# Moving the sum of two scan directions and its gate product behind the next head's conv in a gated recurrent mixer

### Which function is being tuned?

```python
def rglru_direction(xc, h0, wa, ba, wx, bx, lam, reverse):
    r = sigmoid(einsum('blhi,hij->blhj', xh, wa) + ba)
    i = sigmoid(einsum('blhi,hij->blhj', xh, wx) + bx)
    log_a = -LRU_C * r * softplus(-lam)
    a = exp(log_a)
    u = sqrt(-expm1(2.0 * log_a)) * (i * xc)
    a_cum, h = lax.associative_scan(_lin_combine, (a, u), reverse=reverse, axis=1)
    h = h + a_cum * h0[:, None, :]
...
    y_l = hf + hb                                   # sum of the two directions
    y_s = gelu(u) * (einsum(w_s, layernorm(gelu(v))) + b_s)
    y = concatenate([y_l * silu(ga), y_s * silu(gb)], axis=-1)
    out = rmsnorm(x + g_x * (y @ w_out), final_g)   # 2048 tokens x 1024
```

### What was edited?

In the loop over heads, the sum and `y` of head h-1 no longer stand between the scans and the weighted inputs of head h, but behind the conv and the cast for head h+1. The first `gg` of head h moves from ahead of the third conv piece to behind `y`. In the last pass (h = 7) the sum and `y` of head 6 keep their place.

```diff
                     dve_u(e, s - 1)
                     dve_scan(e, s - 2)
                     dve_scan(e, s - 1)
-                    dve_sum(e, h - 1)
-                    dve_y(e, h - 1)
+                if h == 7:
+                    dve_sum(e, 6)
+                    dve_y(e, 6)
                 dve_w(e, s)
                 if h < 7:
                     dve_w(e, s + 1)
                     dve_conv(e, h + 1, 0)
                     dve_conv(e, h + 1, 1)
-                    dve_gg(e, h, 0)
                     dve_conv(e, h + 1, 2)
                     dve_cast(e, h + 1)
+                    if h >= 1:
+                        dve_sum(e, h - 1)
+                        dve_y(e, h - 1)
+                    dve_gg(e, h, 0)
                     dve_mix(e, h, 0)
                     dve_fin(e, h, 0)
                     dve_gg(e, h, 1)
```

### What does the profiler show before the change?

The page is one execution under the profiler, slowest core; times in us unless marked ns, Lnnn a source line. Parts: engine busy times, 40 slices in busy tenths (PEclk is TensorE's granted clock), DMA queues, the critical chain, the costliest instruction groups (busy, mean ns, idle before and its releaser), DMA issues.

```text
span 627.4 us, 7566 instructions; the slowest of 8 cores (623.1 to 627.4 us)
## 1 busy us (share of the span) xinstructions
PE 498.4 (79%) x2498; PEld 238.4 (38%) x2498; DVE 483.7 (77%) x461; ACT 377.0 (60%) x378; POOL 69.9 (11%) x105
## 2 busy tenths in 40 slices
PE   0146979999969869859859769869869779999993
PEld 0132555544434424424424424424423334444441
DVE  2352998975289889889889889889889996886554
ACT  2127755635987787886887787787788860222111
POOL 0003422220100101100101100100000000111001
PEclk9999989999979969989989979979989899999998
DMA  7999995004231514921516941511210385465332
GB/s 210 338 336 299 216 220 95 1 2 67 26 34 17 76 18 54 170 21 17 76 18 65 135 45 17 77 17 18 51 18 1 92 275 171 164 208 198 139 130 100
DMA packets 55254, 66.37 MB, mean 106 GB/s; under 512 B 40304, under 2 KB 40304, under 8 KB 55152
## 3 DMA queue, kind: packets, MB, share of 16 engines
q0 software_dynamic: 39808, 15.99, 24.0%
q1 hardware_dynamic: 15408, 49.89, 23.9%
HBM read 69.81 MB, written 14.16 MB: 134 GB/s over the span
## 4 chain that ended last, share of the span: by engine, by line
PE 34%; DVE 26%; issue 18%; ACT 10%; DMA 9%; SPq 1%; DVEq 1%; ACTq 0%; POOLq 0%; POOL 0%
PE ps L893 16%; PE ps L827 6%; PE ps L848 6%; DVE ti L564 5%; DVE ti L584 4%; DMA adaW<-w_in 4%; DVE xc L551 3%; ACT a L423 3%; DVE ti L570 2%; DMA adaW<-ada_w 2%; DVE ps L607 2%; DMA xmT<-yspill 2%; ACT tr L431 2%; DVE ti L590 2%; PE ps L837 2%
## 5 line engine op out<-in xcount | busy, mean ns | idle before, releaser
L848 PE MATMUL ps<-xmT,wr 128*128 128x512 bf16 x768 | 193.2, 407 | 21.2 <-DVE xc L551 19.9
L848 PEld LDWEIGHTS ps<-xmT,wr 128*128 128x128 bf16 x768 | 78.3, 103 | 124.9 <-issue 49.8
L551 DVE SCALAR_TENSOR_TENSOR xc<-ps,par,xc 128x770 f32<-128x770 f32 x72 | 72.7, 1018 | 23.6 <-ACT xc L367 18.2
L827 PE MATMUL ps<-W,xmT 128*128 128x512 bf16 x256 | 61.5, 399 | 8.8 <-DVE W L652 5.2
L837 PE MATMUL ps<-xmT,wr 128*128 128x388 bf16 x384 | 64.9, 327 | 0.1
L893 PE MATMUL ps<-W,V 128*128 128x512 bf16 x256 | 59.8, 379 | 3.1 <-ACT sp L392 2.9
L278 POOL DMA_DIRECT2D wr<-w_in x32 | 28.7, 898 | 280.2 <-PE ps L848 236.2
L878 PE MATMUL ps<-xcb,wg 128*128 128x512 bf16 (+1 forms) x160 | 42.9, 357 | 12.8 <-ACT tr L413 10.4
L893 PE MATMUL ps<-ti,xmT 128*128 128x512 bf16 x192 | 48.2, 388 | 3.4 <-DMA xmT<-yspill 3.4
L413 ACT ACTIVATE ti<-ps,der 128x1024 f32<-128x1024 f32 (+1 forms) x48 | 40.7, 905 | 12.5 <-PE ps L878 12.5
L837 PEld LDWEIGHTS ps<-xmT,wr 128*128 128x128 bf16 x384 | 36.9, 97 | 26.4 <-issue 0.6
(11 more groups left out here) (89 smaller groups left out, 672.3 us busy)
## 6 DMA issues: line engine op xcount, KB each, us to landing
xin<-x SPq DMA_DIRECT2D x16, 512.0 KB, 11.5
wr<-w_in POOLq DMA_DIRECT2D x32, 256.0 KB, 5.1
out<-tr SPq DMA_DIRECT2D x16, 512.0 KB, 3.0
adaW<-ada_w SPq DMA_DIRECT2D x4, 1024.0 KB, 11.5
V<-ada_w SPq DMA_DIRECT2D x4, 1024.0 KB, 20.6
adaW<-w_in SPq DMA_DIRECT2D x4, 1024.0 KB, 21.4
gub<-x SPq DMA_DIRECT2D x8, 512.0 KB, 4.7
a<-x SPq DMA_DIRECT2D x8, 512.0 KB, 4.6
```

What stands on the lines that cost most here:

```text
L551: e.scalar_tensor_tensor(out=xcp, in0=src[:, :, tp:tp + 385], scalar=par[:, P_CW + h * 4 + tp:P_CW + h * 4 + tp + 1], in1=xcp, op0=ALU.mul ...
L827: i = e.matmul(pslice(c + hf * 512, 512), lhsT=xmT[:, k * XP + o:k * XP + o + 128], rhs=W16[:, k * 1024 + hf * 512:k * 1024 + (hf + 1) * 5 ...
L848: m = e.matmul(pslice(c + b * 512, 512), lhsT=wr[:, slot * 1024 + k * 128:slot * 1024 + (k + 1) * 128], rhs=xmT[:, k * XP + o:k * XP + o + ...
```

### How fast was the old version?

| what | value |
|---|---|
| time, median of 3 runs | 630.13 us (629.9 to 630.19) |
| profiled execution: its own time | 629.02 us |
| its span on the slowest core | 627.4 us |
| TensorE matmul busy | 498.4 us (79%) |
| VectorE busy | 483.7 us (77%) |
| ScalarE busy | 377.0 us (60%) |
| start of the sum (L590) in two heads in a row | 301.00 and 348.15 us |

### Did it help?

Run time stayed within half a per cent, down by 0.31%.

The changed kernel is faster by about 2 us: the ratio of its time to that of the kernel before is 0.9969, with a 95% interval of 0.9954 to 0.9983 (median 628.04 us against 630.32 us, 20 runs each). Three slow runs of the kernel before, of 650.7 to 668.5 us, are left out of the ratio. Ratios are used throughout, since another chip gives the kernel before another time (630.3 us here, 628.2 us beside the experiments).

What follows compares the result with a forecast made beforehand. The prediction took VectorE to bound the head loop. It summed 0.5 us a head over six heads and about one more for head 0 to 4 us in all, giving 626.2 us, range 622.8 to 629.4.

Steps and rivals of the forecast that it cites:

- VectorE's wait of 2.1 us for the gelu: VectorE before gg 0: its 2.10 us wait for ScalarE's gelu vanishes, the gelu being ready long before.
- lost its slack: ScalarE in the head loop: second gelu waits for gg 0, using up its 2.62 us of waiting for ga.
- 46.6 us from one head to the next: Head loop, from one first conv to the next: 46.6 us against 47.1 before.
- half of ScalarE's 1.6 us wait for the gates behind `ga`: ScalarE behind ga: of its 1.6 us wait for the gate matmuls perhaps half falls away.
- Head 0: First head, which has no sum to place: about 1 us gained.
- the loop's term: Head loop: 0.5 us gained a head over six heads.
- The strongest counter-case: ScalarE's late ga delays gates another microsecond per head; loop about 47.5 us, kernel 632.5 us; slower given 0.12.

### Why the prediction had the right sign and twice the size

It forecast 626.2 us, 4 us less than before: 0.5 us in each of six heads, and 1 us in head 0. Measured is a ratio of 0.9969, which is 2 us. The 2 us came from head 0; the loop behind it gained nothing in the mean, because TensorE's clock was low at the gate products in 16 of 56 heads and the changed order leaves no slack to absorb that.

- **What was right.** VectorE's wait of 2.1 us for the gelu vanished. ScalarE, whose second gelu waits in the one `sp` buffer for the first `gg`, lost its slack and paced the loop. The forecast was 46.6 us from one head to the next; 46.36 us was measured on every core in heads with the full clock at the gates, against 47.14 us before. The forecast let half of ScalarE's 1.6 us wait for the gates behind `ga` stand; in these heads all of it was gone.
- **Head 0.** The forecast gave it 1 us. From its cast to its long forward scan every core took 53.2 us before and 51.0 us after (on the slowest cores 143.74 to 196.96 and 145.05 to 196.07), 2.2 us less: with no sum to place, the whole wait is gained.
- **The step that failed** is the loop's term, "0.5 us a head over six heads", 3 us. By the start of the long forward scan, once per head, these six took 282.8 or 282.9 us on every core before and 282.2 us after in the mean of the eight cores, 0.7 us less. The last interval, for which the forecast had no term, gave these 0.7 us back (26.7 to 27.4 us). From the first to the last scan the cores took 309.2 to 309.7 us before and 307.9 to 311.2 us after, 309.5 us in the mean both times. Six heads at 46.36 us and a last one of 27.15 us would be 305.3 us, 4.2 us less than before. Two small delays in the third and fifth head gave back 0.35 and 0.6 us. The rest, 16 heads on eight cores of about 1.6 us each, or 3.2 us per core, is the cost of a low TensorE clock at the gate products.
- **Why the clock counts now.** The prediction took the gates at one pace. In a long head the granted clock was 0.68 in the stretch of the gates (in it 0.50, its level of 1.2 GHz, from 241 to 243 us, and from 244 us on 1.00, 2.4 GHz) and 1.00 in the same stretch of a short head; before it fell, TensorE had waited 1.06 us for VectorE and 2.09 us for ScalarE. Eight matmuls then took 2.80 us instead of 1.89. As ScalarE reads the gates and has no slack left behind them, that delay reaches the scan. The kernel before had low clock as well, but at other places (1.00 at the gates of all 56 heads), and its ScalarE had up to 3.8 us of waiting for VectorE before the tap. With the product `gg` moved alone, the clock was low at the gates in 26 of 48 full heads, and they took no longer than the others. The Trainium skill, "TensorE: Matmul & The Clock Gate", section "A second HAM failure mode: psum-queue depth-cycling", describes a kernel whose short idle times between groups of matmuls make the clock go back and forth; this trace agrees, with 0.68 after waits of 1.06 and 2.09 us. The same two waits stood before the gates of six short heads, in which the clock stayed at 1.00; what decides that is not shown.
- **Shown by intervention.** With TensorE's waits filled by repeated products, the granted clock in the loop rose from 0.94 to 1.00 and every long head but the first disappeared, on all eight cores. The ratio to the kernel before was 0.9936 (0.9914 to 0.9957) instead of 0.9969 (0.9954 to 0.9983), although the filling itself cost 2.5 us in its first head.
- **The main cause of the measured outcome** is that the change has two halves with opposite effects, which the prediction took as one. The product `gg` moved alone gives 614.65 us, a ratio of 0.978, since VectorE loses its wait and ScalarE keeps 3.1 us of slack before the tap. The sum and `y` moved alone give a ratio of 1.004. Together they give 0.9969: the 4.6 us of sum and `y` ahead of `gg` hold back the second gelu, the roots and `ga`, ScalarE takes over the loop, and every low clock at the gates lands on the path. With a second buffer for the gelu the changed kernel's ratio is 0.9869, so that buffer's wait makes up about half of the loss. Left are a new wait of `ga` for the late `y` to be spilled (4.0 us in that run), the later `fin` products (the last of the spatial gate), for whose bank the gates wait, and the low clock, with which a head of that run took up to 1.5 us more than on cores at the full clock. How the remaining gap to 0.978 divides between these was not tried.
- **The strongest counter-case** of the prediction, a loop of about 47.5 us set by ScalarE, came true in part: the six heads of the slowest core average 47.05 us ((478.38 - 196.07) / 6). The prediction put it down to the bank that `ga` holds, and the runs show the clock.

The 0.35 and 0.6 us of the third and fifth head are there on every core, in the changed kernel and with TensorE's waits filled. Nearly all of them is one longer pause of VectorE per head, 0.52 or 0.54 us instead of 0.17, ahead of the cast and ahead of `y`; in the fifth ScalarE's four small gates add 0.2 us (3.06 us instead of 2.85).

```profile
319.57 1.37 DVE L558 CAST xcb<-xc 128x2307 bf16<-128x2307 f32 x1 [0.52 <-DVE xc L551]
...
416.61 2.29 DVE L597 TENSOR_TENSOR ystg<-ti,ystg 128x2048 bf16<-128x2048 f32 x1 [0.54 <-DVE ti L590]
```

The kernel before has such a pause too, in its first head (0.46 us), where the wait for the gelu behind it took it up (1.75 us instead of 2.11). With `gg` alone moved, VectorE has one in the first, third and fifth head, and these are the heads of 45.3 us instead of 44.94. What causes the pauses is open.

### What carries over to other kernels?

When a change moves two pieces of work, price each alone: what one piece frees, the other may use up by delaying a buffer's reader. Before taking up another engine's slack, look at what that slack absorbs: with 3.1 us of it left, a low TensorE clock at the gates cost a head nothing, and without it about 1.6 us per affected head. Work that nobody awaits soon, such as the sum and `y`, should not stand ahead of a product that frees a single buffer.

### What did the runs show of the hardware?

The long heads were quantised: a head took its shortest time (46.36 us, or 46.7 and 46.9 in the third and fifth interval) or some 1.6 us more, on all eight cores. Extra matmuls made the kernel faster: some 364 more (2,862 against 2,498) and 32 us more of TensorE's busy time on the page (530.4 against 498.6 us) removed the low clock from the loop, and the kernel's ratio went from 0.9969 to 0.9936.
